# One transfer and one semaphore per expert in a four-slot weight ring

**Profile.** One profiled execution on the slowest core, in us unless ns is written; L12 is line 12 of the kernel. 1 busy time (PEld: TensorE's weight loads), 2 busy tenths in 40 slices (PEclk: granted clock), 3 DMA queues, 4 the chain that ended last, 5 costly groups with the idle time before them and its releaser, 6 DMA issues.

```text
span 930.0 us, 15017 instructions
## 1 busy us (share of the span) xinstructions
PE 868.6 (93%) x5662; PEld 559.8 (60%) x5662; DVE 506.3 (54%) x1110; ACT 349.9 (38%) x688; POOL 22.3 (2%) x41
## 2 busy tenths in 40 slices
PE   8999999999999999988887799999899999999995
PEld 7778558888977533433333389877665455455452
DVE  5877578466356656332233576887854533333335
ACT  5674445446445322222222457744621111111113
POOL 1010111000000000000000000000000000000000
PEclk9999999999999999999999999999999999999998
DMA  9655882545408999999999978530839999999991
GB/s 356 253 209 209 343 336 83 189 179 206 181 13 360 418 422 427 423 425 427 424 424 423 428 268 338 215 137 1 317 106 414 426 426 425 426 425 425 424 423 54
DMA packets 29184, 288.43 MB, mean 310 GB/s; under 512 B 3112, under 2 KB 5576, under 8 KB 7888
## 3 DMA queue, kind: packets, MB, share of 16 engines
q1 hardware_dynamic: 25632, 281.40, 73.8%
q0 software_dynamic: 1136, 3.74, 1.2%
q10 hardware_dynamic: 2368, 2.64, 0.8%
HBM read 286.70 MB, written 1.06 MB: 309 GB/s over the span
## 4 chain that ended last, share of the span: by engine, by line
PE 60%; DMA 20%; DVE 12%; ACT 4%; issue 3%; SPq 1%; DVEq 0%; ACTq 0%
DMA ring<-in_experts 17%; PE bank L1113 10%; PE bank L703 7%; PE bank L705 7%; PE bank L704 7%; PE bank L1133 7%; PE bank L1161 4%; PE bank L1118 2%; DVE ring_r L525 2%; PE bank L1072 2%; DMA ring<-in_ada 1%; PE bank L1125 1%; PE bank L829 1%; DMA ring<-in_lat 1%; PE bank L794 1%
## 5 line engine op out<-in xcount | busy, mean ns | idle before, releaser
L525 DVE TENSOR_TENSOR ring_r<-ring,ring_r 128x1024 fp32r<-128x1024 f32 (+1 forms) x84 | 99.4, 1212 | 68.5 <-ACT ring_r L518 68.3
L1113 PE MATMUL bank<-ring,arena 128*64 128x256 f32 x1056 | 121.2, 382 | 2.3 <-DMA ring<-in_experts 1.9
L518 ACT ACTIVATE ring_r<-ring 128x1024 fp32r<-128x1024 f32 (+1 forms) x84 | 85.1, 1046 | 68.7 <-PE bank L705 66.8
L703 PE MATMUL bank<-HT_r,ring_r 128*128 128x256 f32 x352 | 101.7, 289 | 1.5 <-DVE arena_r L2009 0.7
L705 PE MATMUL bank<-HT_r,ring_r 128*128 128x256 f32 x352 | 99.6, 283 | 0.0
L1113 PEld LDWEIGHTS bank<-ring,arena 128*64 128x64 f32 x1056 | 74.6, 137 | 39.7 <-issue 6.5
L1133 PE MATMUL bank<-ring,arena 128*64 128x512 f32 (+1 forms) x512 | 96.7, 604 | 0.5 <-DVE arena L2502 0.5
L1731 ACT ACTIVATE arena<-bank 128x256 f32<-128x256 f32 (+1 forms) x65 | 31.8, 490 | 147.2 <-PE bank L1113 84.2
L1118 PE MATMUL bank<-ring,arena 128*32 128x512 f32 x496 | 59.6, 598 | 24.1 <-DMA ring<-in_experts 24.1
L704 PE MATMUL bank<-XN_r,ring_r 128*128 128x256 f32 x288 | 81.5, 283 | 0.0
L2475 DVE SCALAR_TENSOR_TENSOR arena<-bank,arena,HT 128x512 f32<-128x512 f32 x33 | 24.8, 750 | 102.2 <-PE bank L1133 102.2
(11 more groups left out here) (483 smaller groups left out, 1418.7 us busy)
## 6 DMA issues: line engine op xcount, KB each, us to landing
ring<-in_experts SPq DMA_DIRECT2D x64, 2048.0 KB, 17.2
ring<-in_experts SPq DMA_DIRECT2D x64, 1024.0 KB, 14.3
ring<-in_ada SPq DMA_DIRECT2D x12, 2048.0 KB, 9.0
ring<-in_win SPq DMA_DIRECT2D x5, 2048.0 KB, 13.1
ring<-in_hy SPq DMA_DIRECT2D x3, 2048.0 KB, 18.3
ring<-in_mk SPq DMA_DIRECT2D x2, 2048.0 KB, 12.8
ring<-in_mv SPq DMA_DIRECT2D x2, 2048.0 KB, 9.6
ring<-in_wo SPq DMA_DIRECT2D x2, 2048.0 KB, 8.1
```

The lines of the kernel that those rows point to most:

```text
L518: nc.scalar.activation(R(h), w, ACT.Copy).then_inc(sem("w_high"), 1)
L525: nc.vector.tensor_tensor(R(w), w, R(h), ALU.subtract).then_inc(sem("w_low"), 1)
L703: mm(ps, R(ah), R(bh), start=first, stop=False)
L1113: last = mm(gu_bank[g * wide:(g + 1) * wide, 0:256], xw[:, k, :], w[k // 4][:, o:o + 256], start=k == 0, stop=k == KD - 1)
```

**Starting point.**

| what | value |
|---|---|
| time, median of 3 runs | 932.19 us (931.49 to 934.33) |
| profiled execution, its own time | 931.9 us |
| span in the profile | 930.0 us |
| PE busy (share of the span) | 868.6 us (93%) |
| DVE, ACT busy | 506.3 us (54%), 349.9 us (38%) |
| ring queue: bytes, share of 16 engines | 281.40 MB, 73.8% |
| 2048 KB expert transfers, median from issue to landing | 17.2 us, x64 |
| 1024 KB expert transfers in the ring, median | 14.3 us, x64 |
| chain that ended last: PE, DMA, DVE | 60%, 20%, 12% |
| of it `ring<-in_experts` | 17% |
| idle of PE before L1118, ended by `ring<-in_experts` | 24.1 us |

**Computes.**

```python
for g in range(N_GROUPS):
    a = jnp.einsum('td,edf->tef', t, w_gate[g])
    b = jnp.einsum('td,edf->tef', t, w_up[g])
    m = jax.nn.silu(a) * b * combine[:, g, :, None]
    y = y + jnp.einsum('tef,efd->td', m, w_down[g])
```

**Modification.** Gate, up and down of an expert are loaded by one transfer of 3072 KB, which raises `slot_full`. A refill waits for `down_done` alone. PE waits for `slot_full` before `gate_up` and for nothing more before `down`. The expert kept outside of the ring still comes in its own parts.

```diff
                 for e in range(RING):
-                    load(base + e, w[e, :, 0:GU], GU)
-                    sp.dma_start(ring[:, slot(base + e), GU:SLOT], w[e, :, GU:SLOT]
-                                 ).then_inc(sem(f"slot_down{e}"), 16)
+                    load(base + e, w[e, :, :], SLOT)
...
-                        sp.wait_ge(sem("gu_done1"), last_user + 1)
-                        sp.dma_start(ring[:, slot(base + q), 0:GU], w[e, :, 0:GU]).then_inc(sem(f"slot_full{slot(base + q)}"), 16)
                         sp.wait_ge(sem("down_done1"), last_user + 1)
-                        sp.dma_start(ring[:, slot(base + q), GU:SLOT], w[e, :, GU:SLOT]).then_inc(sem(f"slot_down{q}"), 16)
+                        sp.dma_start(ring[:, slot(base + q), :], w[e, :, :]).then_inc(sem(f"slot_full{slot(base + q)}"), 16)
                 with sp.Fori(first, NE - RING + 1, RING) as e0:
                     for r in range(RING):
                         q = (r - 1) % RING if b == 0 else r
                         s = slot(base + q)
                         src = w[bass.ds(e0 + r, 1)].rearrange("a p f -> p (a f)")
-                        sp.wait_ge(sem(f"gu_done{b + 1}"), e0 + (r - RING + 1))
-                        sp.dma_start(ring[:, s, 0:GU], src[:, 0:GU]).then_inc(sem(f"slot_full{s}"), 16)
                         sp.wait_ge(sem(f"down_done{b + 1}"), e0 + (r - RING + 1))
-                        sp.dma_start(ring[:, s, GU:SLOT], src[:, GU:SLOT]).then_inc(sem(f"slot_down{q}"), 16)
+                        sp.dma_start(ring[:, s, :], src).then_inc(sem(f"slot_full{s}"), 16)
...
                     src = w[bass.ds(e, 1)].rearrange("a p f -> p (a f)")
-                    sp.wait_ge(sem("gu_done2"), NE - RING + 1)
-                    sp.dma_start(ring[:, slot(base), 0:GU], src[:, 0:GU]).then_inc(sem(f"slot_full{slot(base)}"), 16)
                     sp.wait_ge(sem("down_done2"), NE - RING + 1)
-                    sp.dma_start(ring[:, slot(base), GU:SLOT], src[:, GU:SLOT]).then_inc(sem("slot_down0"), 16)
+                    sp.dma_start(ring[:, slot(base), :], src).then_inc(sem(f"slot_full{slot(base)}"), 16)
...
                     q = rung(e, r)
-                    ahead = 16 * (NE // RING - (q == RING - 1)) if b == 2 else 0
-                    more = 0 if b == 1 and r == 0 and not (isinstance(e, int) and e < RING) else 16
-                    pe.wait_ge(sem(f"slot_down{q}"), (e - r) * (16 // RING) + more + ahead)
                     return ring[:, slot(base + q), GU:SLOT]
```

**Forecast.** The prediction took the weight transfers to bound both expert stages. Late first refills cost 4.9 us in each stage and the wait for down 1.9 us, 11.7 us in all, giving 943.9 us, range 938.5 to 948.

**After the run.** The kernel now needs 1.0% more time.

The changed kernel takes 942.19 us (median of 4, 940.12 to 943.24), the kernel before 931.84 us in the same runs: ratio 1.0101, 95% interval 1.0084 to 1.0118. Timed again on another occasion it took 943.15 us beside 933.71 us, ratio 1.0102 (1.0075 to 1.0129).

The account below looks back on a forecast made before the run.

Parts of the forecast that it names:

- the main cause: Refills in both expert stages: the first gate-and-up refill leaves later, so the queue falls behind by 4.9 us per stage.
- whatever holds back the first refill holds back every later one: Ring queue in both expert stages: transfers set the end, so a delayed first refill delays all later ones, 4.9 us per stage.
- The wait for down at the end of a stage: End of second stage: gate and up start on down's arrival, 2.5 us later; 0.6 us slack leaves about 1.9 us.
- the first stage's tail: End of first expert stage: if it also waits for down, 2 us more, named outside the 11.7 us sum.
- The rate unchanged: Ring queue between stage start and end: issues every 6.8 us, less than 7.4, keep the ring fed at 425 GB/s.
- A higher rate for longer rows: Refill transfers, strongest opposing case: 24 KB rows move faster; a rate 3.5% higher would repay all and give 930 us.
- The one issue saved per expert: Transfer issues: one issue of 0.33 us saved per expert, off the path, so not in the sum.

**Why the prediction was right, and where it was not.**

The forecast was 943.9 us within 938.5 to 948; the kernel took 942.19 us, 10.35 us more than before. The direction and the main cause held, and the sum came out close. But one term was missing from it, one was too large, a gain was left out, and the account of where the queue's lead is lost was too simple.

**Main cause: every refill leaves late, and the queue runs dry near the start of each expert stage.** With two transfers kept and only the gate-and-up refills held back until the down projection had freed its part of the slot too (`down_done`), the kernel took 941.4 us beside 933.75 us, 7.7 us more. In the changed kernel the queue moved 2 GB/s in the first 10 us of the second stage, where it had moved 202: 4.7 us of queue time. PE finishes `gate_up` of expert e+1 before `down` of expert e. So at each `down_done` the old kernel could send down of one refill and gate and up of the next at once, 7.4 us of work for the queue until the next `down_done` 6.97 us later. The changed one can send nothing before the first `down_done`, and stays one transfer of gate and up behind.

**The size of that cost: right in the second stage, too large in the first.** The prediction put 4.9 us on each stage, the transfer time of gate and up at 425 GB/s. With the late issue alone the second stage took 4.71 us more. In the first stage the last `gate_up`, counted from the gathering of the tokens, came 4.4 us later, and the first part of the profile (that stage and the block behind it) took 3.54 us more. Two profiles of one kernel differ by 1.6 us in that part, so how much of the miss is real isn't shown.

**The step that failed: "whatever holds back the first refill holds back every later one".** It makes the first refill the place of the loss, so that sending it early should give all back. It didn't: with gate and up of the first refill of each stage sent early and all others left as changed, the kernel took 940.88 us beside 933.75 us before, still 7.1 us more, and the hole in the queue only moved on by one refill (240 GB/s in the 10 us where the changed kernel had 374). The lead has to be given to each refill, until the queue has built a backlog. A backlog grows only by what a transfer is longer than a step of PE: 7.32 less 6.8 us in the first stage, 7.32 less 6.97 us in the second. With the first 7 and 8 refills sent early the kernel took 935.44 us, and the changed kernel 943.15 us beside it; 6 us were forecast from those differences, 7.7 us measured, and 6.55 us in the two parts of the profiles. What is left of the hole then shows behind the eighth refill, as 1.6 us of queue time. That kernel is still 1.46 us behind the old one in the second stage, no more than the joined wait alone cost there (1.66 us). For the sum this misreading cost nothing, as the change holds back all refills.

**The wait for down at the end of a stage: right in the second, left out in the first.** PE now starts an expert when down too has landed. With the old issue times and this joined wait alone, the whole kernel took 938.14 us beside 933.75 us. The second stage took 1.66 us more, where 1.9 us were predicted. The sum left the first stage's tail out and named 2 us for it as a possible addition; the first part of the profile took 3.93 us more with the joined wait alone, and 2.53 us more when the wait was added to the late issue. So that addition belonged in the sum. What lies above down's 2.5 us is not explained by a run; the traces show that with the joined wait the queue moves less at the end of the first stage (363 GB/s from 520 to 530 us, 426 before).

**"The rate unchanged": wrong.** The prediction kept 425 GB/s. A higher rate for longer rows stood only as the way in which the change could come out level or better, at 3.5% more. The rate rose by 1.2%, to 430 GB/s. With both late issue and joined wait but an expert still in two transfers the rate was 426 GB/s and the kernel took 947.05 us, 13.3 us more than before, where the changed kernel took 10.35 and 9.44 us more: 3 to 4 us given back. By the traces an expert took 7.39 us there ((912.95 - 757.70) / 21) and 7.32 us in the changed kernel ((907.94 - 754.28) / 21), over 29 refills 2.2 us in the second stage. So that effect was real, at a third of the size that it needed.

So the misses offset each other, and part of the forecast's closeness is luck: the first stage's tail was left out of the sum, while its late issue was put too high and the gain in rate was left out. With an expert still in two transfers, where no gain in rate hides the rest, the 13.3 us measured stand beside the 11.7 us of the sum. In the second stage 4.9 + 1.9 = 6.8 us were predicted, 6.90 us measured with the two transfers kept, and 5.12 or 4.56 us with one.

The Trainium skill's page "DMA: Bandwidth & Descriptors", section "Rules for kernel authors", advises to issue a transfer early and to wait for its semaphore late. This case's runs agree, with a price on each half: the late issue cost 7.7 us, the early wait 4.4 us.

The one issue saved per expert takes 0.33 us on the sync engine. No run separates what it is worth; the prediction put it off the path.

**What to carry to other kernels.**

Before merging two transfers, look at what each of them waits for: the merged one leaves at the later release and arrives at the later end, and where the transfers bound the stage, queue time lost when the queue runs dry is not made up. Count what is in the queue at each release against the time until the next one. Here a transfer was only 5% longer than a compute step (7.32 against 6.97 us in the second stage), so a backlog of 4.9 us would take some 14 rounds to build, which is an estimate from these two figures. Giving one round its lead back only moves the hole, so an experiment that restores a lead has to restore it for many rounds.

**What the hardware showed that was not expected.**

Two contiguous parts of 16 and 8 KB per partition moved at 425 to 426 GB/s in the steady middle of four kernels, one part of 24 KB at 429 to 431 GB/s in all that had it. The packets of the ring's queue fell by 9216, 144 for each of 64 experts: as many as 128 rows and 16 more. With 2 and 15 experts split again they rose by 288 and 2160, which is 144 for each split too. If all of the gain were per packet, it would be (7.39 - 7.32) us over 144/16 = 9 packets per engine, some 8 ns each; this is an estimate. The Trainium skill's page "DMA: Bandwidth & Descriptors", section "Where 436 GB/s comes from", puts the ceiling of the ports at 435.2 GB/s; the 430 to 431 GB/s measured here lie just under it.
